# A two-layer diffusion trunk on four cores: another place for eight weight blocks, another order of two evictions, and channel sums on VectorE

### Which function is being tuned?

```python
def modulation(cond, w, b):
    m = (jax.nn.silu(cond) @ w + b)[:, None, :]
    return jnp.split(m, 3, axis=-1)            # shift, scale, gate

# both layers, D_MODEL = 2048
shift, scale, gate = modulation(c, ada_w[layer], ada_b[layer])
h = rms_norm(x, norm_g[layer]) * (1 + scale) + shift
# layer 0: attention in, [A | B | gate], out
qa, ka, va, qb, kb, vb, z = jnp.split(h @ w_in, ATTN_SPLITS, axis=-1)
...                                            # attention with cached keys and values
out = (jnp.concatenate([oa, ob], axis=-1) * jax.nn.silu(z)) @ w_out
# layer 1: conv module
a, g, z = jnp.split(h @ w_in, 3, axis=-1)
u = a * jax.nn.sigmoid(g)
u = depthwise_conv(u, dw, width=31) + dw_b     # lax.conv_general_dilated
y = jax.nn.silu(layer_norm(u, ln_g, ln_b)) * jax.nn.silu(z)
out = y @ w_out
x = x + gate * out
# at the end: y = rms_norm(x, final_g)
```

### What does the change do?

In PLAN each "w" of the eight modulation cycles, and of the cycles "waa" behind them, stands two places further ahead. VectorE makes the low part of a cycle's weight block at the end of the cycle before its vector is copied, instead of behind that copy. ScalarE empties the accumulators of the first keys and values before it stores the transposed cache keys, instead of after. For mean and variance VectorE sums four tiles at a time into channel_sums, four such sums in all, so that each bank takes 4 matmuls instead of 16; the squares are made in four parts.

```diff
-PLAN = "m" * 8 + "wmmmm" * 6 + "waaw"
-PLAN += "w" + "waa" * 11
+PLAN = "m" * 6 + "wmmmm" * 6 + "wmmaaw"
+PLAN += "aaw" * 11 + "w"
...
+        sums = sb("channel_sums", [P, 4, P], F32, area)
...
-            def mean_over_channels(name, rows):
+            def mean_over_channels(name, ready):
                 bank = fill(name, 0)
-                for f in range(KT):
-                    end = pe.matmul(bank[:, 0:kd.out], mean[:], rows[:, f, 0:kd.out], start=(f == 0), stop=(f == KT - 1))
+                for j in range(4):
+                    pe.wait_ge(ready, j + 1)
+                    end = pe.matmul(bank[:, 0:kd.out], mean[:], sums[:, j, 0:kd.out], start=(j == 0), stop=(j == 3))
                 end.then_inc(side_ready, 1)
...
                     elif name == "mu":
-                        pe.wait_ge(conv_done, 4)
-                        mean_over_channels("mu", convT)
+                        mean_over_channels("mu", conv_done)
                     elif name == "var":
                         vectors(blocks_before(U_P) - 4)
-                        pe.wait_ge(var_in, 1)
-                        mean_over_channels("var", silu)
+                        mean_over_channels("var", squares_in)
```

ScalarE, first the order of the evictions (the block moved up, the rest as it was), then the squares:

```diff
             feed(9)
+            act.wait_ge(h_ready, KT)
...
+            chunk_done(act, C_KVA)
+            for t in range(kd.sets):
+                bank, done = acc_of(kd, C_KVA, t)
+                act.activation(ka[:, t], bank[:, 0:A_KV * P], ACT.Copy)
+                act.activation(v[:, t, 0:A_KV * P], bank[:, A_KV * P:N], ACT.Copy).then_inc(done, 1)
+            act.drain().then_inc(kn_ready, 1)
+            act.drain().then_inc(v_ready, 1)
             if not kd.ctx:
-                act.wait_ge(h_ready, KT)
                 for i in range(3):
                     bank = bank_of("ck", i)
...
                 act.drain().then_inc(kt_ready, 3)
...
-            act.activation(silu[:, :, 0:kd.out], convT[:, :, 0:kd.out], ACT.Square)
-            act.drain().then_inc(var_in, 1)
+            for j in range(4):
+                act.activation(silu[:, 4 * j:4 * j + 4, 0:kd.out], convT[:, 4 * j:4 * j + 4, 0:kd.out], ACT.Square)\
+                    .then_inc(var_in, 1)
+            act.drain()
```

VectorE:

```diff
             for g in range(PIECES):
                 copies_to(g + 1)
-                feed(g)
                 bank = bank_of("mod", g)
...
+                feed(g + 1)
...
+            def sum_of_tiles(rows, j):
+
+                tiles = rows[:, 4 * j:4 * j + 4, 0:out].rearrange("p f t -> p t f")
+                return dve.tensor_reduce(sums[:, j, 0:out], tiles, mybir.AxisListType.X, ALU.add)
...
-                    dve.drain().then_inc(conv_done, 1)
+                    dve.drain()
+                    sum_of_tiles(convT, f // 4).then_inc(conv_done, 1)
...
             dve.drain().then_inc(centred, 1)
+            for j in range(4):
+                dve.wait_ge(var_in, j + 1)
+                sum_of_tiles(silu, j).then_inc(squares_in, 1)
             bank = bank_of("var", 0)
```

More of the change, by code:

```diff
@@ L217, in hybrid_trunk @@
         tmp = sb("tmp", [P, 2, N])
+        area = ExitStack()
+        sums = sb("channel_sums", [P, 4, P], F32, area)
+        area.close()
         pT = sb("probs_t", [P, 2, KEYS])
@@ L249, in hybrid_trunk @@
         u_done = sem("u_done"); ut_ready = sem("u_t_ready"); conv_done = sem("conv_done"); zeroed = sem("zeroed")
-        centred = sem("centred"); var_in = sem("squares_of_conv"); ln_full = sem("ln_full"); lt_ready = sem("ln_tanh_ready")
+        centred = sem("centred"); var_in = sem("squares_of_conv"); squares_in = sem("squares_summed"); ln_full = sem("ln_full"); lt_ready = sem("ln_tanh_ready")
         y2_ready = sem("y2_ready")
@@ L749, in scalar_program @@
             feed(9)
-            if not kd.ctx:
-                act.wait_ge(h_ready, KT)
[L752 to L760, removed]
+            act.wait_ge(h_ready, KT)
             def store_k(i):
@@ L774, in scalar_program @@
             act.drain().then_inc(v_ready, 1)
+            if not kd.ctx:
+                for i in range(3):
+                    bank = bank_of("ck", i)
+                    n = min(4, KV - 4 * i)
+                    last = act.activation(kT[:, 4 * i:4 * i + n, SEQ:KEYS],
+                                          bank[:, 0:n * P].rearrange("p (a b) -> p a b", a=n), ACT.Copy)
+                    last.then_inc(free("ck", i), 1)
+                act.drain().then_inc(kt_ready, 3)
             for c in range(C_KB, C_VB):
```

### What did one profiled run look like?

One profiled execution on the slowest core, in us unless ns is written; L12 is line 12 of the kernel. 1 busy time (PEld: TensorE's weight loads), 2 busy tenths in 40 slices (PEclk: granted clock), 3 DMA queues, 4 the chain that ended last, 5 costly groups with the idle time before them and its releaser, 6 DMA issues.

```text
span 717.5 us, 7643 instructions; the slowest of 8 cores (618.8 to 717.5 us)
## 1 busy us (share of the span) xinstructions
PE 654.8 (91%) x2894; PEld 386.2 (54%) x2894; DVE 360.9 (50%) x523; ACT 227.6 (32%) x347; POOL 2.7 (0%) x6
## 2 busy tenths in 40 slices
PE   0787887889999999998999997999999999999994
PEld 0455554676665767765666665544444444553331
DVE  1134234451332588777656686403988988133103
ACT  2331122253332586665756673100000000141002
POOL 0000000000000000000000000000000000000001
PEclk9998898899999999999999999999999999999998
DMA  7999999939999999999989999899888888849921
GB/s 222 424 421 420 421 416 363 384 121 397 384 411 411 422 421 421 420 422 396 336 319 344 350 380 382 338 421 421 321 292 309 292 286 309 293 142 422 417 74 40
DMA packets 34622, 247.23 MB, mean 345 GB/s; under 512 B 4016, under 2 KB 4016, under 8 KB 4880
## 3 DMA queue, kind: packets, MB, share of 16 engines
q1 hardware_dynamic: 34576, 246.64, 88.2%
HBM read 245.92 MB, written 0.70 MB: 344 GB/s over the span
## 4 chain that ended last, share of the span: by engine, by line
PE 88%; DVE 5%; DMA 2%; issue 2%; ACT 1%; SPq 1%; DVEq 1%; ACTq 0%
PE acc L474 31%; PE vec_acc L410 12%; PE acc L479 10%; PE acc L480 9%; PE acc L481 9%; PE acc L436 3%; PE acc L437 3%; PE acc L438 3%; DVE w_lo L949 2%; PE side L606 2%; DMA w_raw<-in_mods 1%; PE side L586 1%; PE side L513 1%; PE side L492 1%; PE side L656 1%
## 5 line engine op out<-in xcount | busy, mean ns | idle before, releaser
L949 DVE TENSOR_TENSOR w_lo<-w_raw,w_hi 128x1024 fp32r<-128x1024 f32 x136 | 160.7, 1222 | 76.5 <-ACT w_hi L713 70.7
L474 PE MATMUL acc<-w_raw,h 128*128 128x512 f32 x384 | 166.0, 592 | 0.0
L713 ACT ACTIVATE w_hi<-w_raw 128x1024 fp32r<-128x1024 f32 x136 | 137.6, 1051 | 72.1 <-DMA w_raw<-in_weights 55.5
L474 PEld LDWEIGHTS acc<-w_raw,h 128*128 128x128 f32 x384 | 72.4, 190 | 88.5 <-issue 88.0
L410 PE MATMUL vec_acc<-w_raw,cond_cols 128*32 128x512 f32 x768 | 95.3, 609 | 21.3 <-DMA w_raw<-in_mods 20.6
L479 PE MATMUL acc<-w_hi,seq_hi 128*128 128x512 f32 x224 | 93.0, 415 | 3.7 <-ACT v L772 2.2
L480 PE MATMUL acc<-w_lo,seq_hi 128*128 128x512 f32 x224 | 88.3, 394 | 0.0
L481 PE MATMUL acc<-w_hi,seq_lo 128*128 128x512 f32 x224 | 88.3, 394 | 0.0
L479 PEld LDWEIGHTS acc<-w_hi,seq_hi 128*128 128x128 f32 x224 | 42.5, 190 | 33.8 <-issue 17.5
L474 PE MATMUL acc<-w_raw,y_t 128*86 128x512 f32 x128 | 56.1, 592 | 1.4 <-issue 1.4
L1188 DVE TENSOR_TENSOR products<-u_t,params 128x2666 f32<-128x2666 f32 x16 | 47.0, 2937 | 16.7 <-ACTq L886 15.6
(11 more groups left out here) (139 smaller groups left out, 516.2 us busy)
## 6 DMA issues: line engine op xcount, KB each, us to landing
w_raw<-in_weights SPq DMA_DIRECT2D x132, 1024.0 KB, 8.8
w_raw<-in_ada_w SPq DMA_DIRECT2D x64, 1024.0 KB, 8.1
w_raw<-in_mods SPq DMA_DIRECT2D x32, 1024.0 KB, 13.1
x_seq<-in_x_seq SPq DMA_DIRECT2D x2, 1024.0 KB, 6.8
bias<-in_biases SPq DMA_DIRECT2D x1, 1536.0 KB, 10.5
final_g<-in_final_g SPq DMA_DIRECT2D x1, 1024.0 KB, 14.9
cache_k_rows<-in_cache_k SPq DMA_DIRECT2D x1, 640.0 KB, 9.5
v<-in_cache_v SPq DMA_DIRECT2D x1, 640.0 KB, 6.0
```

The lines of the kernel that those rows point to most:

```text
L474: end = pe.matmul(out, rows, half_of(raw, W_LOADS[u], n)[:, cols], start=(kt == 0), stop=(kt == KT - 1))
L713: act.activation(w_hi[:, hi_slot(n)], half_of(raw, i, n), ACT.Copy).then_inc(hi_ready, 1)
L949: dve.tensor_tensor(half_of(w_lo, i, n), half_of(raw, i, n), w_hi[:, hi_slot(n)].bitcast(F32), ALU.subtract).then_inc(lo_ready, 1)
```

### What were the times without the change?

| | |
|---|---|
| time, median of 3 | 720.92 us (716.87 to 722.58) |
| the profiled execution's own time | 719.27 us |
| its span, slowest core (core 4) | 717.5 us |
| spans of cores 0, 2, 4, 6 | 698.1, 713.6, 717.5, 714.2 us |
| PE busy | 654.8 us (91%) |
| DVE busy | 360.9 us (50%) |
| ACT busy | 227.6 us (32%) |
| moved by DMA | 247.23 MB, mean 345 GB/s |

### What did the forecast say?

The stream of 1 MB blocks sets the pace to about 110 us, then TensorE's waits leave transfers partly idle; 13 us (front) + 5.6 us (channel sums), about 19 us, off 720.9 gives 702 us, 8 times in 10 between 694 and 712.

### Did it help?

The edit saved 1.6% of the run time.

The changed kernel takes 708.43 us (median of 4 runs, 707.99 to 709.21) against 719.91 us of the kernel before in the same comparison (716.87 to 722.58): a ratio of 0.9843, with a 95% interval of 0.9801 to 0.9885. It is 11.5 us faster; forecast were 19 us. The profiled execution's spans are 703.4, 702.3, 705.7 and 706.4 us on cores 0, 2, 4 and 6 (before: 698.1, 713.6, 717.5 and 714.2).

What follows compares the result with a forecast made beforehand.

Steps and rivals of the forecast that it cites:

- The waits for w_lo: TensorE's 17.3 us in 8 waits for w_lo and 2.2 us for the accumulators: most of these 19.5 us should go.
- the limit: Past the transfer time left unused, the transfers limit the gain, so not all removed waits shorten the span.
- The step that failed: Front: transfer time unused from 140 to 170 us, 12.4 us by share, about 14 by rate, taken as 13 us gain.
- The channel sums: TensorE's sums of 3.70 + 3.80 us fall to about 1.9, saving 5.6 us; VectorE's extra sums fall in idle time.
- The strongest way to slower: TensorE waits for single blocks, falls to the lower clock more often, ends near 728 us; slower by over 1%: 0.04.
- Evictions ahead of the cache keys: TensorE waits 2.2 us for accumulators that ScalarE empties after the cache keys; counted in the 19.5 us mostly to go.

### Why was the prediction right in its direction and too large in one term?

**What made it faster.** Two things, each measured by itself: VectorE making the low part of a weight block before it waits for the next vector (6.1 us, ratio 0.9915), and the channel sums taken from 16 matmuls to 4 (4.1 us, ratio 0.9943). The new PLAN alone brought nothing (ratio 1.0014). The two together are 10.2 of the 11.5 us; the rest is within the intervals, each of which is about 2 us to either side.

**The waits for w_lo.** The prediction had most of 17.3 + 2.2 us of TensorE's waits go (for w_lo, the low part that VectorE makes of a weight block, and for the accumulators). They did: 5.0 us are left, and none for the accumulators. It had the limit right as well, that past this the transfers decide.

**The step that failed: how much of it shortens the span.** The prediction valued the front at 13 us, by the transfer time that stood unused from 140 to 170 us (12.4 us by share, 14 by rate). Measured were 4.8 us at the last modulation piece, 7.3 at the gate rows and 5.7 at layer 1. The unused transfer time was no measure of the gain, for two reasons that can be read in the rows:

- The last modulation block has to land before the front can end, and up to 108 us the queues of the kernel before were full at 420 GB/s, so that a faster TensorE could not make the blocks of this stretch land sooner. TensorE was only about 8 us behind them. In the kernel before the last modulation block was issued at 106.7 us on core 4, landed 7.1 us later, at 113.8, and was used at about 122 us. In the changed kernel it landed only at 121.3 us, and TensorE was waiting for it; on cores 2 and 6 that was at 118.0 and 119.4 us, against landings at 113.8 and 113.5 before. Three fences of core 4 show it. The first is the kernel before: the last four modulation blocks, the first matmul of the next weight block behind its wait, and the last columns. The second is the issue of its last modulation block, and the time to its landing. The third is the changed kernel: the last modulation block and the last columns.

```profile
119.42 3.64 PE L410 MATMUL vec_acc<-w_raw,cond_cols 128*32 128x512 f32 x32
125.22 0.79 PE L436 MATMUL acc<-w_hi,seq_hi 128*128 128x512 f32 x1 [2.16 <-DVE w_lo L949]
...
132.42 0.95 PE L492 MATMUL side<-pick_sum,vector_rows 128*128 128x1 f32 x8
```

```profile
106.72 0.33 SPq L343 DMA_DIRECT2D w_raw<-in_mods  x1
w_raw<-in_mods SPq DMA_DIRECT2D x1, 1024.0 KB, 7.1
```

```profile
121.31 1.07 PE L413 MATMUL vec_acc<-w_raw,cond_cols 128*32 128x512 f32 x8 [1.42 <-DMA w_raw<-in_mods]
...
127.90 0.95 PE L495 MATMUL side<-pick_sum,vector_rows 128*128 128x1 f32 x8
```

Up to the last modulation block core 4 had thus gained under 1 us of its 4.5 at the last columns; the rest came behind it. When the w_lo waits went, TensorE caught up with the stream and stood in waits for landing blocks instead: 31.1 us against 20.6, so 10.5 us of the 14.5 us of removed waits (17.3 + 2.2 less 5.0) came back under another name (1.0 of them at the very first block, 21.2 us against 20.2). With half of the modulation bytes left out, the changed kernel took 696.2 us instead of 708.4 and the kernel before 720.4, as ever: the limit had moved from VectorE's order to the landing of the blocks. This is the main cause of the smaller gain: with half of the modulation bytes in both kernels the same change is worth 24.2 us, and with all of them 11.5.
- The transfer time that was idle came after that, from 140 us on, and there TensorE waited for no block, before or after. These are its waits from 145 to 460 us in the changed kernel, core 4, and no DMA stands among them:

```profile
PE acc L482 <- DVE w_lo L951: 6.8, 4, 2.6
PE side L609 <- DVE softmax_stats L1085: 2.1, 1, 2.1
PE side L589 <- ACTq L841: 1.4, 2, 0.7
PE side L616 <- DVE gain L1020: 1.1, 1, 1.1
```

The transfers did win back the time (share 1.01 instead of 0.59 from 140 to 170 us), but blocks that come earlier to an engine that is already 28 of 30 us busy buy little. From the last columns to the gate rows, where this stretch lies, the gain grew by 2.5 us, and 2.2 us of that is the wait for the accumulators.

The Trainium skill, in "DMA: Bandwidth & Descriptors", section "Where 436 GB/s comes from", puts the ceiling of the 16 ports at 435.2 GB/s; the traces here stay just under it, at 420 GB/s on core 4 from 18 to 108 us in the kernel before and 421 over the same stretch with VectorE's order alone. The Trainium skill, in "Perfetto Trace Analysis", section "Optimization Strategy", says that a kernel can have several regimes, with another most contended engine in each. This case shows it: the transfers bind until the last modulation block is used (at 121.3 us on core 4 of the changed kernel), and TensorE behind it.

**A price that the prediction had too low.** The prediction counted a wait for w_lo by its length. In the kernel before it cost more, since TensorE came out of it at the lower clock. Behind the wait that ended at 111.4 us on core 4 the granted clock was 0.53 until 114.8 us and the matmuls started 0.43 us apart; from 115.2 us it was 1.00 and they started 0.23 us apart, which are the two levels, 1.2 and 2.4 GHz. From columns to columns such a piece took 13.8 us (104.7 to 118.5), with 2.2 us of waits; in the changed kernel a piece with its blocks landed took 10.6 us (105.1 to 115.6), with 0.5 us of waits and a granted clock of 1.00. So 3.3 us went where 1.7 us of waits went. What the stream let through of this is small: with half of the modulation bytes in both kernels, the last columns come at 113.2 us with the change and at 132.0 without it, 18.8 us apart, though only 10.8 us of w_lo waits went (17.3 to 6.5 on core 4); with all the bytes they are 4.8 us apart.

**A cost that the prediction did not name.** With the weight block two places further ahead, its slot is still held while later modulation blocks are done with theirs, and the front of core 4 moved 405 GB/s instead of 420. With the block one place ahead it was 420 again, the last piece came 2.4 us sooner and layer 1 began 1.9 us sooner, in one execution each; the time, 706.97 us against 708.43, is not told apart. An estimate for core 4, where the last modulation block landed 7.5 us later than before: one place later in PLAN is 1 MB, 2.5 us at 420 GB/s; 15 GB/s less over 90 us is 3.2 us; and 185 instead of 223 GB/s in the first 18 us is 1.6 us. The last of these is taken for chance, since nothing in the change acts there: the kernel before with half of the later modulation blocks' bytes, whose first eight blocks are whole, began core 4 with 189 GB/s.

**Given back.** Between the gate rows and layer 1 the changed kernel lost 1.6 of the 7.3 us: this stretch took 213 us on each of its three cores and 211.4 before. The waits for w_lo in it don't explain that on every core: they rose from 4.3 to 5.8 us on cores 2 and 6, but on core 4 they were 5.8 and 5.9 us. Nor is it shown to come from the change, as single cores of kernels with the old order there also took 213 us (core 4 with the sums alone, core 2 with VectorE's order alone). The cause stays open.

**The channel sums.** Predicted 5.6 us, with VectorE's new sums in idle time. The stretch shrank by 5.2 us in the changed kernel and by 5.3 with the sums alone, where the time fell by 4.1. The mechanism holds: VectorE's last partial sum was done 1.9 us before TensorE asked for it. The 4.1 us are not told apart from the 5.3 us of the stretch, as the interval of the time is 2.2 to 6.0 us.

**The strongest way to slower.** It had TensorE wait for single blocks and, between the waits, fall to the lower clock more often. The first came true in the front, and behind it TensorE waited for no block from 145 to 460 us. The second happened too, but was outweighed: on core 4 the granted clock fell to 0.81 from 90 to 108 us, where it had been 0.91, and from 97.5 to 101.5 us, behind a wait of 1.4 us for a block that landed at 95.7 us, it was 0.50. But from 54 to 90 us it rose from 0.86 to 1.00 and from 108 to 140 us from 0.88 to 1.00, and over the whole span of core 4 from 0.975 to 0.983. A share under 1 is a mean of the two levels over the stretch.

**Evictions ahead of the cache keys.** The prediction had ScalarE's new order take away TensorE's wait of 2.2 us for the accumulators. It went with the whole change, but it went also in the kernel with the new PLAN alone, where ScalarE has its old order. So the two modulation blocks that now stand there are enough to cover it. ScalarE's order was not tried by itself.

### What carries over to other kernels?

Idle transfer time is worth something only where an engine waits for a transfer; look at the stretch before it, and ask when the last block that the stage needs can land at the full rate. When a wait is taken away in a stage whose queues are already full, expect it back as a wait for data, and count only the distance between the engine and the stream: here about 8 us at the last modulation block, where 19.5 us of waits were in sight. When the stream is not the limit, a wait can be worth more than its length, if the engine comes out of it at the lower clock. To find which of two limits holds, halve the bytes and keep the work: here it moved one kernel by 12 us and the other by nothing.

### What did the runs show that was not expected?

- A block placed earlier in a ring of eight costs depth, since its slot is filled again only after it is used: on core 4 the front ran at 391 GB/s two places ahead with VectorE's old order and at 405 with the new one, and at 420 one place ahead.
- The context core, which has half the matmul work in the front, gained nothing. Its span was 703.4 us in the profiled execution of the changed kernel and 698.3 to 699.0 in the other three, against 698.1 before. In it TensorE waits for the convolution on VectorE, 21.8 us before and 24.1 after the partial sums were added there. In three of the four runs it is now 7 to 9 us from the slowest core, where it was 19 before, so further gains on the latent cores alone would soon end at it.
